# Seam columns on ScalarE, narrow scan steps on GpSimd, and earlier or later DMAs in an encoder layer on eight cores

## What was changed

- **Seam:** ScalarE writes the seam. In the first pass it makes `zcarry` from the last column of z ahead of each middle tap; in the second it copies the carried column, writes column 1 with `zcarry` as bias, and the middle tap covers the other 1023. `zlast`, L1416, L1421, L1427 and the product at step 21 with its wait for GpSimd are gone from VectorE.
- **Scan:** `scan_step` takes the engine. For sequences 1 and 2 the "across" steps go to GpSimd: 6 instructions after each of steps 16 to 21, 8 ahead of each factor of tiles 0 to 2, 8 after each of steps 40 to 43, 12 ahead of tiles 7 to 9 until 60 are done per half. VectorE keeps "in" (2 per step, u 2 to 15 and 25 to 38) and "carry" (`CARRY_AT`, in tiles 3 to 6 and 9 to 12).
- **S5 inputs:** `Ub` is loaded into `ctab` (as `Ubh`) once `Fs` is made, ahead of the stores of y tiles 14 and 15. The reload of the tables waits for the S5 products instead. The S5 products no longer wait for tile 15's residual; the evacuations wait for the store of tile 14 and for `v_yo` of tile 15.
- **Down weights:** converted in two halves in the heads of sequence 1 instead of ahead of the gated unit of sequence 0.
- **x loads:** the next sequence's first three x tiles are issued in tiles 3, 5 and 7 of the output projection, the fourth with norm weights and `wv` in tile 9.

```diff
+CARRY_AT = {3: 8, 4: 8, 5: 8, 6: 4, 9: 8, 10: 8, 11: 8, 12: 4}
...
+        Ubh = ctab[:, 0:8192].rearrange("p (k g j) -> p k g j", k=2, g=32)
...
             if s == 1:
-                sync.wait_ge(*a_Fs[s, 7])
+                sync.wait_ge(*p_y[s, 15])
                 sync.wait_ge(*st_cst[0])
...
-                if i == 1 and s < NSEQ - 1:
-                    sync.wait_ge(*v_mixs[s, 14])
-                    sync.wait_ge(*g_mixs[s, 15])
-                    sp_norm_ahead(sync, s + 1)
+                if s < NSEQ - 1 and i in (3, 5, 7):
+                    if i == 3:
+                        sync.wait_ge(*v_mixs[s, 14])
+                        sync.wait_ge(*g_mixs[s, 15])
+                    j = (i - 3) // 2
+                    sync.dma_start(out=xt[j], in_=x_d[s + 1, j * 128:(j + 1) * 128, :]).then_inc(*l_xt[j](s + 1, j))
+                if s < NSEQ - 1 and i == 9:
+                    sp_norm_ahead(sync, s + 1, 3)
...
-            if sc is not None:
-                for c in range(2):
-                    sync.dma_start(out=Ub[:, :, c * 16:(c + 1) * 16, :].rearrange("p k g j -> p k (g j)"),
+                if i == 13 and sc is not None:
+                    sync.wait_ge(*a_Fs[sc, 7])
+                    for c in range(2):
+                        sync.dma_start(out=Ubh[:, :, c * 16:(c + 1) * 16, :].rearrange("p k g j -> p k (g j)"),
...
+                    if s == 1 and hh in (1, 2) and n == 5:
+                        gpsimd.dma_start(out=wD[(hh - 1) * 1408:hh * 1408, :], in_=w_down_d[(hh - 1) * 1408:hh * 1408, :]).then_inc(*cv_dn(hh - 2))
...
         def pool_glu(gpsimd, s):
-            if s == 0:
-                for c in range(2):
-                    gpsimd.dma_start(out=wD[c * 1408:(c + 1) * 1408, :], in_=w_down_d[c * 1408:(c + 1) * 1408, :]).then_inc(*cv_dn(c - 1))
...
+                    if u >= 16:
+                        across(0, 6)
...
+                            if i < 3:
+                                across(0, 8)
...
+                    if u > NCT + 17:
+                        across(1, 8)
             for i in TILES[1]:
+                if i < 10:
+                    across(1, 12)
...
         def act_s5out(scalar, s):
             if s > 0:
-                for i in (13, 14, 15):
-                    scalar.wait_ge(*st_y[i % 3][s - 1, i])
+                scalar.wait_ge(*st_y[14 % 3][s - 1, 14])
+                scalar.wait_ge(*v_yo[s - 1, 15])
...
+                    if p == 0:
+                        scalar.activation(out=zcarry[:, c, vg:vg + 1], in_=z[:, HALF - 1:HALF], func=AF.Identity, scale=cw[:, ch, 0:1], bias=cb[:, ch:ch + 1])
...
+                    else:
+                        if vg == 0:
+                            scalar.activation(out=acc[u % 2][:, :, 0], in_=cpart[:, c, :], func=AF.Copy)
+                        scalar.activation(out=acc[u % 2][:, vg, 1:2], in_=z[:, 0:1], func=AF.Identity, scale=cw[:, ch, 1:2], bias=zcarry[:, c, vg:vg + 1])
...
                     vector.wait_ge(*a_z[s, u, vg])
-                    if p == 1 and vg == 0:
-                        vector.tensor_copy(out=A_[:, :, 0], in_=cpart[:, c, :]).then_inc(*v_set(s, u))
...
-                    if p == 1:
-                        vector.tensor_tensor(out=A_[:, vg, 1:2], in0=A_[:, vg, 1:2], in1=zcarry[:, c, vg:vg + 1], op=ALU.add).then_inc(*v_add(s, u, vg))
-                        vector.wait_ge(*v_add[s, u, vg])
...
-                if 2 <= u < NCT:
-                    scan(0, 3)
-                if u >= NCT + 3:
-                    scan(1, 3)
+                if 2 <= u < 16:
+                    scan(0, "in", 2)
+                if NCT + 3 <= u < NCT + 17:
+                    scan(1, "in", 2)
...
             else:
-                tensor.wait_ge(*v_x2[s - 1, 15])
                 tensor.wait_ge(*l_ub[0][s])
...
+                        elif s > 0:
+                            tensor.wait_ge(*v_x2[s - 1, 15])
```

More of the change, by code:

```diff
@@ L47, with scan_steps @@
 FS_AT = {(3, 14): 0, (3, 15): 1, (3, 17): 2, (3, 18): 3, (4, 2): 4, (4, 3): 5, (4, 4): 6, (4, 5): 7}
+def scan_steps(kind):
+    return [(m, o) for m, (k, j) in enumerate(SCAN) if k == kind for o in range(4)]
+CARRY_AT = {3: 8, 4: 8, 5: 8, 6: 4, 9: 8, 10: 8, 11: 8, 12: 4}
 def part_order():
@@ L423, in sp_program, with sp_norm_ahead @@
                 sync.wait_ge(*st_y[i % 3][NSEQ - 1, i])
-        def sp_norm_ahead(sync, s):
-            for i in range(NX):
+        def sp_norm_ahead(sync, s, first=0):
+            for i in range(first, NX):
                 sync.dma_start(out=xt[i], in_=x_d[s, i * 128:(i + 1) * 128, :]).then_inc(*l_xt[i](s, i))
@@ L745, in pool_ffn, with across @@
         def pool_ffn(gpsimd, s):
+            left = {hf: scan_steps("across") for hf in range(2)} if s < NSEQ - 1 else {0: [], 1: []}
+            def across(hf, n):
+                for _ in range(n):
+                    if left[hf]:
+                        m, o = left[hf].pop(0)
+                        scan_step(gpsimd, s + 1, hf, m, o)
             for u in range(2 * NCT):
@@ L1305, in dve_ret, with scan_done, scan_step @@
                 vector.scalar_tensor_tensor(out=on[b4 % 2], in0=pbf(6 + b4 % 2), scalar=gain[:, h:h + 1], in1=sd, op0=ALU.mult, op1=ALU.mult).then_inc(*v_on(s, h, b4))
-        def dve_scan(vector, s, hf, m, o):
+        def scan_done(s, hf, m):
+            return g_scan if s > 0 and SCAN[m][0] == "across" else v_scan
+        def scan_step(eng, s, hf, m, o):
             kind, j = SCAN[m]
+            done = scan_done(s, hf, m)
             X, tA, tB, G = (Sx, scA, scB, 32) if s == 0 else (Sh, shA, shB, 16)
@@ L1325, in dve_scan @@
             if s > 0 and m == 0 and o == 0:
-                vector.wait_ge(*l_sh[hf][s])
+                eng.wait_ge(*l_sh[hf][s])
             if o == 0:
                 if m > 0:
-                    vector.wait_ge(*v_scan[s, hf, m - 1, 3])
-                vector.tensor_tensor(out=t0, in0=src, in1=Ka, op=ALU.mult).then_inc(*v_scan(s, hf, m, 0))
+                    eng.wait_ge(*scan_done(s, hf, m - 1)[s, hf, m - 1, 3])
+                eng.tensor_tensor(out=t0, in0=src, in1=Ka, op=ALU.mult).then_inc(*done(s, hf, m, 0))
             elif o == 1:
-                vector.tensor_tensor(out=t1, in0=swp, in1=Kc, op=ALU.mult).then_inc(*v_scan(s, hf, m, 1))
+                eng.tensor_tensor(out=t1, in0=swp, in1=Kc, op=ALU.mult).then_inc(*done(s, hf, m, 1))
             elif o == 2:
-                vector.wait_ge(*v_scan[s, hf, m, 1])
-                vector.tensor_tensor(out=dst, in0=dst, in1=t0, op=ALU.add).then_inc(*v_scan(s, hf, m, 2))
-            else:
-                vector.wait_ge(*v_scan[s, hf, m, 2])
-                vector.tensor_tensor(out=dst, in0=dst, in1=t1, op=ALU.add).then_inc(*v_scan(s, hf, m, 3))
+                eng.wait_ge(*done[s, hf, m, 1])
+                eng.tensor_tensor(out=dst, in0=dst, in1=t0, op=ALU.add).then_inc(*done(s, hf, m, 2))
+            else:
+                eng.wait_ge(*done[s, hf, m, 2])
+                eng.tensor_tensor(out=dst, in0=dst, in1=t1, op=ALU.add).then_inc(*done(s, hf, m, 3))
         def dve_s5out(vector, s):
             if s > 0:
-                for i in (13, 14, 15):
-                    vector.wait_ge(*st_y[i % 3][s - 1, i])
+                vector.wait_ge(*st_y[14 % 3][s - 1, 14])
+                vector.wait_ge(*v_yo[s - 1, 15])
             for n in range(1, 16, 2):
@@ L1384, in dve_ffn, with scan @@
             sc = s + 1 if s < NSEQ - 1 else None
-            left = [(hf, m, o) for hf in range(2) for m in range(len(SCAN)) for o in range(4)]
-            def scan(hf, n):
+            left = {(hf, kind): scan_steps(kind) for hf in range(2) for kind in ("in", "carry")}
+            def scan(hf, kind, n):
                 for _ in range(n if sc is not None else 0):
-                    if left and left[0][0] == hf:
-                        h_, m, o = left.pop(0)
-                        dve_scan(vector, sc, h_, m, o)
+                    if left[hf, kind]:
+                        m, o = left[hf, kind].pop(0)
+                        scan_step(vector, sc, hf, m, o)
             def finish(p):
@@ L1402, in finish @@
                     inst.then_inc(*v_x2(s, i))
-                    scan(p, 4)
+                    if i in CARRY_AT:
+                        scan(p, "carry", CARRY_AT[i])
                     vector.wait_ge(*g_rs3[s, i])
                     vector.scalar_tensor_tensor(out=x1[i % 3], in0=x1[i % 3], scalar=stat[:, 5, i:i + 1], in1=nfbc, op0=ALU.mult, op1=ALU.mult).then_inc(*v_yo(s, i))
-                    scan(p, 4 if p == 0 else 7)
             for u in range(2 * NCT):
@@ L1683, in pe_s5out @@
                         out = pbf(n % 4)[:, gg * 256:(gg + 1) * 256]
-                        tensor.matmul(out, lhsT=Ub[:, 0, g, :], rhs=WX[:, g, 128:384], start=True, stop=False)
-                        tensor.matmul(out, lhsT=Ub[:, 1, g, :], rhs=WX[:, g, 0:256], start=False, stop=False)
+                        U_ = Ub if s == 0 else Ubh
```

(2 more changed lines are left out.)

24 lines of the change are left out of this document (8 added, 16 removed).

## The program it belongs to

```python
def _conv_ffn(h, w_up, conv_w, conv_b, w_down):
    z = h @ w_up
    zp = jnp.pad(z, ((0, 0), (1, 1), (0, 0)))
    z = zp[:, :-2] * conv_w[0] + zp[:, 1:-1] * conv_w[1] + zp[:, 2:] * conv_w[2] + conv_b
    val, gate = jnp.split(z, 2, axis=-1)
    return (jax.nn.gelu(gate) * val) @ w_down

def _trunk(x, ...):
    h = _rms_norm(x, norm_mix[i])
    q, k, v, g, u = jnp.split(h @ w_in[i], ...)
    x = x + jnp.concatenate([_retention(q, k, v, g, ...), _s5(u, ...)], axis=-1) @ w_out[i]
    x = x + _conv_ffn(_rms_norm(x, norm_ffn[i]), w_up[i], conv_w[i], conv_b[i], w_down[i])
    return _rms_norm(x, norm_final)
```

## The kernel as it stood

| what | us |
|---|---|
| median of the runs shown (3047.98 to 3236.86, 3 runs) | 3192.75 |
| the profiled execution | 3059.73 |
| its span on the slowest core (core 6) | 3057.9 |
| spans of all cores | 3021.8 to 3057.9 |
| TensorE busy on core 6 | 2512.8 (82%) |
| VectorE busy | 1900.3 (62%) |
| ScalarE busy | 1209.9 (40%) |
| GpSimd busy | 874.0 (29%) |

### Profiler output for the unedited kernel

How to read it: one execution, slowest core, us unless ns; L and a number is a source line. 1 busy time by engine, 2 the same in 40 slices (tenths; PEclk the granted TensorE clock), 3 DMA queues, 4 the chain that set the end, 5 groups by cost and what they waited for, 6 DMA issues and landing times.

```text
span 3057.9 us, 40129 instructions; the slowest of 8 cores (3021.8 to 3057.9 us)
## 1 busy us (share of the span) xinstructions
PE 2512.8 (82%) x12936; PEld 1225.2 (40%) x12936; DVE 1900.3 (62%) x2671; ACT 1209.9 (40%) x1599; POOL 874.0 (29%) x975
## 2 busy tenths in 40 slices
PE   0287676658977899889978977799989979999998
PEld 0144333324533344334444543344433444444443
DVE  7944878236444596698535444596689535763762
ACT  1234334625445343234345444443234254441441
POOL 3002346212145232133112054332133111331330
PEclk9798988778988799999988998799999989999999
DMA  8348564698300532412488400441421554423212
GB/s 85 75 104 227 85 73 56 146 226 259 158 18 17 194 141 76 152 57 109 152 255 271 176 25 8 174 164 65 149 77 65 190 208 164 172 69 110 69 49 97
DMA packets 126058, 379.70 MB, mean 124 GB/s; under 512 B 20928, under 2 KB 59456, under 8 KB 110016
## 3 DMA queue, kind: packets, MB, share of 16 engines
q1 hardware_dynamic: 86320, 343.07, 32.5%
q0 software_dynamic: 39536, 34.07, 9.0%
HBM read 311.32 MB, written 119.26 MB: 141 GB/s over the span
## 4 chain that ended last, share of the span: by engine, by line
PE 63%; DVE 17%; issue 8%; ACT 5%; DMA 4%; another core or an unknown queue 1%; POOL 1%; DVEq 1%; SPq 0%; ACTq 0%; POOLq 0%
PE ph L1789 22%; PE ph L1768 14%; PE ph L1596 5%; PE ph L1727 5%; DVE big L1418 3%; PE ph L1539 3%; DVE big L1146 2%; PE ph L1506 2%; PE ph L1710 1%; ACT big L885 1%; DVE big L1296 1%; DVE big L1332 1%; DMA x_s<-big 1%; DVE big L1421 1%; PE ph L1479 1%
## 5 line engine op out<-in xcount | busy, mean ns | idle before, releaser
L1789 PE MATMUL ph<-big 128*128 128x512 bf16 x4224 | 966.3, 394 | 52.6 <-DVE big L1429 29.6
L1789 PEld LDWEIGHTS ph<-big 128*128 128x128 bf16 x4224 | 423.1, 101 | 594.6 <-issue 202.9
L1000 ACT ACTIVATE big<-ph,big 128x1024 f32<-128x1024 f32 x264 | 317.5, 1203 | 478.0 <-PE ph L1789 423.6
L1768 PE MATMUL ph<-big 128*128 128x512 bf16 x2112 | 460.5, 381 | 5.0 <-DVE big L1429 3.7
L1418 DVE SCALAR_TENSOR_TENSOR big<-ph,big 128x1023 f32<-128x1023 f32 x264 | 337.7, 1279 | 98.6 <-ACT big L1000 98.0
L1596 PE MATMUL ph<-big 128*128 128x512 bf16 x1152 | 310.1, 421 | 10.0 <-DVE big L1277 10.0
L1768 PEld LDWEIGHTS ph<-big 128*128 128x128 bf16 x2112 | 207.0, 98 | 257.9 <-issue 17.5
L754 POOL TENSOR_TENSOR big<-big 128x1023 bf16<-128x1023 f32 x66 | 157.2, 2382 | 346.0 <-ACT big L978 346.0
L715 POOL TENSOR_TENSOR big<-big 128x512 bf16<-128x512 f32 x96 | 129.3, 1347 | 399.6 <-DVE big L1277 399.3
L676 POOL TENSOR_SCALAR big<-big 128x1 f32<-128x1 f32 x144 | 43.4, 301 | 666.1 <-ACT big L985 374.5
L1277 DVE TENSOR_TENSOR big<-ph,big 128x512 f32<-128x512 f32 x192 | 128.2, 685 | 132.6 <-ACT big L873 116.0
(11 more groups left out here) (192 smaller groups left out, 3387.1 us busy)
## 6 DMA issues: line engine op xcount, KB each, us to landing
big<-wU_s SPq DMA_DIRECT2D x66, 1024.0 KB, 4.9
big<-x SPq DMA_DIRECT2D x96, 512.0 KB, 6.3
x_s<-big SPq DMA_DIRECT2D x48, 512.0 KB, 4.4
big<-x_s SPq DMA_DIRECT2D x48, 512.0 KB, 3.5
y<-big SPq DMA_DIRECT2D x48, 512.0 KB, 2.6
big<-wD_s SPq DMA_DIRECT2D x3, 5632.0 KB, 21.4
big<-s5sum_s SPq DMA_DIRECT2D x6, 2048.0 KB, 12.0
big<-s5far_s SPq DMA_DIRECT2D x6, 2048.0 KB, 12.8
```

The source lines that it names most:

```text
L1000: scalar.activation(out=acc[u % 2][:, vg, p:p + HALF], in_=ph[u % 2 * 2 + vg], func=AF.Identity, scale=cw[:, ch, 1:2], bias=cb[:, ch:ch + ...
L1768: inst = tensor.matmul(pbf(down_bank(i) + hf), lhsT=lhsT, rhs=wdn[:, c, hf * 512:(hf + 1) * 512], start=c == 0, stop=c == NCT - 1)
L1789: inst = tensor.matmul(ph[u % 2 * 2 + vg][:, hf * 512:(hf + 1) * 512], lhsT=wup[n % NWU][:, kt, vg, (c % 2) * 128:(c % 2 + 1) * 128], rhs= ...
```

## On the chip

New time over old: 0.9674, so faster.

The changed kernel takes 0.9674 of the time of the kernel before, 95% interval 0.9635 to 0.9713: 3.3% faster, some 100 us. The runs that this rests on took 2947.18, 2950.69 and 2955.81 us; the medians, 2953.25 and 3122.99 us, also hold executions that were disturbed on a die, which ratio and interval leave out. The prediction had 2975, range 2930 to 3050.

What follows compares the result with a forecast made beforehand. TensorE carries most of the chain, VectorE bounds the second passes under the scan, and DMA engines are the busy ones in the output projection. Gains 37 + 28 + 14 + 6 = 85 us from 3059.7 give 2975 us, range 2930 to 3050.

Steps and rivals of the forecast that it cites:

- Second passes, 37 us: FFN second passes, sequences 0 and 1: the step becomes TensorE's, both fall to 215.4 us; gains 18.3 and 19.1, together 37.
- The first pass gains nothing: TensorE has no gap there: FFN first pass: TensorE was seen without a gap, so the change was given no gain there.
- And the sum is the same: Across steps on GpSimd: only VectorE's scaling of tiles 0 to 2 and 7 to 9 stands beside them; total unchanged.
- Conversion, 28 us: Ahead of sequence 0's output projection: without the conversions its weights land in time; gain 28 us, at most 28.25.
- S5 inputs, 7 us each: After `down`, sequences 0 and 1: inputs issued earlier land earlier; 7 us each, 14 in all, range 6 to 20.
- x loads spread, 3 us each: First two output projections: spreading the next sequence's x loads gains 3 us each, 6 in all, range -3 to 10 each.
- they no longer hold the first store: Output projection: once spread, the x loads stop holding the first store for 17 us; behind the 3 us each.
- a wait in tiles 10 to 13: Output projection, sign of being wrong: it waits for x1 stores in these tiles as long as before the change.
- Across steps on GpSimd at nothing: Narrow scan steps on GpSimd: 0.43 us each with waits, fitting under TensorE's steps and the tiles; priced at nothing.
- The slower rival: GpSimd's across steps as a chain: at 1.12 us each they eat the gain, at 1.6 3175 us; chance 0.04.
- DMA traffic is only moved: Rival: S5 stage gains nothing, the projections lose 3 us each and the heads 10; 3011 us; chance 0.11.
- The second pass doesn't follow: Rival: TensorE's lower clock leaves 14 us of 37, 2998 us, or ScalarE and GpSimd bound it, 3012; chance 0.09.

## Looking back

### Why the prediction was right, and where it was not

- *Second passes, 37 us.* Measured 22.3 + 20.9 = 43. The step became TensorE's, as in sequence 2: 212.35 us on the slowest core from the restart to the end of `down` (1468.22 - 1255.87), 215.4 foreseen at a clock of 0.96. The term was right, its mechanism in part: I summed VectorE's load and counted the collision as one of its items. The runs showed that the collision decides: with the seam on VectorE but out of its way the passes are as fast, and of the 12 us that this regained the load explains 3. With the narrow steps on VectorE too, 9 us of a second pass stay unexplained but for the row of the copy.
- *"The first pass gains nothing: TensorE has no gap there."* This step failed: 10.4 + 11.7 = 22 us. On the core that I read, at a clock of 0.94 and 0.91, there was no gap; the traces of cores 0 to 3 have one. At a clock of 0.97 to 0.99 the scan's third instruction met GpSimd's product in the wide steps, 2.65 us in place of 0.69.
- *"And the sum is the same."* This failed too. I asked only where the new instructions on GpSimd would meet VectorE's, and there the meeting cost nothing. It was the old ones that mattered: the change gained by taking VectorE's scan steps and one-column additions out of the reach of GpSimd's product. The Trainium skill ("GPSIMD Engine Reference", section "Key points") states that VectorE instructions with two SBUF inputs contend with GpSimd. The trace agrees: these did, while the taps, which have one input in PSUM, took 1.27 to 1.29 us throughout.
- *Conversion, 28 us.* Measured 25.5, and 24.8 when undone. The heads of sequence 1 cost nothing, as foreseen.
- *S5 inputs, 7 us each.* Measured 5.1 and 4.4, together inside the range of 6 to 20; 4.9 each when undone. The mechanism was right. On the slowest core the last state copy ended at 1469.70, 1.5 us after `down`, as foreseen; the load then took 5.80 and 8.75 us.
- *x loads spread, 3 us each.* Wrong in sign: 2.5 and 4.8 us lost, the second outside the range of -3 to 10, regained with the loads in one piece. The step that failed is the gain taken from "they no longer hold the first store": later stores are held instead, as long or longer, and VectorE's tiles 11, 9 and 13 wait for them. This is the sign of being wrong that the prediction named, a wait in tiles 10 to 13.
- *Across steps on GpSimd at nothing.* Right; 0.41 us each. The slower rival needed 1.12.
- *The range.* The gains it names, 37 + 28 + 20 + 20 = 105, lead to 2955 and not to the 2935 written beside them. The runs, at 2947 to 2956, lie at and past that end, as the sum has no term for the first passes.
- *The rivals.* "DMA traffic is only moved" was right for the projections and for nothing else. "The second pass doesn't follow" did not come.

The terms that were foreseen gave 25.5 + 43.2 + 9.5 - 7.3 = 71 in place of 85; the first passes, which were not, gave 22. That the total came near was luck: the two misses had opposite signs. The 4.6 us of FFN 2 are the clock of one run of the kernel before.

### What to carry to other kernels

Before an instruction is moved to another engine, look at what it runs beside: if its mean is far above its minimum, it may collide, and another place in its own engine's order may do as much as the move. Read the same stage on a core with a higher clock too: here a slower TensorE hid a wait that the other die's cores had. In a stage whose DMA engines were 0.9 busy, spreading a load moved the wait and did not remove it.

### What the runs showed that was not expected

A VectorE instruction that has its operands in SBUF and starts inside a GpSimd product lasts until that ends: 0.69 us became 2.65, one column 0.79 on average in place of 0.15, and a mere copy of two columns 0.70 in place of 0.16. The product lost nothing in that step, 2.38 us where its median is 2.36. But the loss is not always VectorE's. Another step of the same core, where the product started inside VectorE's instruction:

```profile
1056.53 0.69 DVE L1330 TENSOR_TENSOR big<-big 128x512 f32<-128x512 f32 x1
1057.14 0.69 DVE L1332 TENSOR_TENSOR big<-big 128x512 f32<-128x512 f32 x1
```

```profile
1057.21 2.84 POOL L754 TENSOR_TENSOR big<-big 128x1023 bf16<-128x1023 f32 x1 [4.32 <-ACT big L978]
```

Here the scan instruction kept its 0.69 us and the product took 2.84, so in these rows the one that starts later waits, whatever its size. And the die with the lower clock had the faster stage: 168.74 us at 0.94 against 174 at 0.97 to 0.99. On that core the 128x512 scan instructions took 0.69 us on average, on core 0 of the same run 0.99 to 1.30: at that pace they no longer met the product.
